# Hybrid decoder block on eight cores: order of the first loads, of the low halves' products, and two sums of squares

**Trace summary.** One profiled execution on the slowest core, in us unless ns is written; L12 is line 12 of the kernel. 1 busy time (PEld: TensorE's weight loads), 2 busy tenths in 40 slices (PEclk: granted clock), 3 DMA queues, 4 the chain that ended last, 5 costly groups with the idle time before them and its releaser, 6 DMA issues.

```text
span 419.0 us, 5225 instructions; the slowest of 8 cores (414.9 to 419.0 us)
## 1 busy us (share of the span) xinstructions
PE 408.5 (97%) x1962; PEld 340.8 (81%) x1962; DVE 305.4 (73%) x335; ACT 241.3 (58%) x270; POOL 8.9 (2%) x24
## 2 busy tenths in 40 slices
PE   6999999999999999999999999999999999999994
PEld 6888878888888898888888888889878788889883
DVE  1894246685869956889897445474889999989793
ACT  3991143444558825585655135454777698767762
POOL 2000002100000001000000000000000000000000
PEclk9899999999999999999999999999999999999998
DMA  7981114455756527765565154576999999999931
GB/s 182 323 298 51 52 50 119 150 190 177 228 192 222 185 92 185 270 224 193 190 199 163 38 200 152 200 256 220 321 335 314 338 341 321 332 342 320 328 148 50
DMA packets 25000, 88.97 MB, mean 212 GB/s; under 512 B 2960, under 2 KB 3088, under 8 KB 24976
## 3 DMA queue, kind: packets, MB, share of 16 engines
q1 hardware_dynamic: 23760, 85.21, 61.3%
q0 software_dynamic: 928, 3.15, 2.5%
q10 hardware_dynamic: 288, 0.28, 0.2%
HBM read 88.10 MB, written 0.53 MB: 212 GB/s over the span
## 4 chain that ended last, share of the span: by engine, by line
PE 94%; DVE 2%; DMA 2%; ACT 1%; issue 0%; ACTq 0%; DVEq 0%
PE proj L1496 15%; PE proj L1498 14%; PE proj L1500 14%; PE proj L1445 6%; PE proj L1447 6%; PE proj L1449 6%; PE proj L1364 3%; PE proj L1365 3%; PE proj L1366 3%; PE ps_b L1542 3%; DMA vecs<-vectors 2%; PE ps_b L1365 2%; PE ps_a L1365 2%; PE ps_b L1364 2%; PE ps_a L1364 2%; PE ps_b L1366 2%
## 5 line engine op out<-in xcount | busy, mean ns | idle before, releaser
L530 ACT CAST w_hi<-raw 128x1024 fp32r<-128x1024 f32 x79 | 82.5, 1048 | 91.8 <-PE proj L1500 43.1
L803 DVE TENSOR_TENSOR w_lo<-raw,w_hi 128x1024 fp32r<-128x1024 f32 x79 | 95.8, 1221 | 47.0 <-ACT w_hi L530 46.6
L803 DVE TENSOR_TENSOR late_split<-late_raw,late_split 128x1024 fp32r<-128x1024 f32 x31 | 37.4, 1219 | 3.6 <-ACT late_split L530 3.6
L1445 PE MATMUL proj<-h_hi,w_hi 128*128 128x512 f32 x112 | 35.9, 402 | 0.0
L530 ACT CAST late_split<-late_raw 128x1024 fp32r<-128x1024 f32 x31 | 32.3, 1053 | 4.9 <-DMA late_raw<-w_stream 4.5
L1447 PE MATMUL proj<-h_lo,w_hi 128*128 128x512 f32 x112 | 34.6, 390 | 0.0
L1449 PE MATMUL proj<-h_hi,w_lo 128*128 128x512 f32 x112 | 34.6, 390 | 0.0
L1496 PE MATMUL proj<-w_hi,h_hi 128*128 128x512 f32 x96 | 30.0, 394 | 0.0
L1498 PE MATMUL proj<-w_lo,h_hi 128*128 128x512 f32 x96 | 29.6, 390 | 0.0
L1500 PE MATMUL proj<-w_hi,h_lo 128*128 128x512 f32 x96 | 29.6, 389 | 0.0
L803 DVE TENSOR_TENSOR w_lo<-raw,late_split 128x1024 fp32r<-128x1024 f32 x23 | 27.8, 1218 | 0.0
(11 more groups left out here) (305 smaller groups left out, 820.2 us busy)
## 6 DMA issues: line engine op xcount, KB each, us to landing
raw<-w_stream SPq DMA_DIRECT2D x102, 512.0 KB, 4.6
late_raw<-w_stream SPq DMA_DIRECT2D x51, 512.0 KB, 8.7
x_apart<-x_t SPq DMA_DIRECT2D x4, 512.0 KB, 14.0
raw<-x_t SPq DMA_DIRECT2D x3, 512.0 KB, 10.5
raw<-x_t SPq DMA_DIRECT2D x2, 256.0 KB, 6.1
spatial<-w_spatial POOLq DMA_DIRECT2D x1, 512.0 KB, 4.8
hgrn_g<-rows POOLq DMA_DIRECT2D x1, 512.0 KB, 5.5
mixed<-rows POOLq DMA_DIRECT2D x1, 512.0 KB, 5.7
```

The source lines that it names most:

```text
L530: nc.scalar.copy(w_hi[h][:], raw[slot][:]).then_inc(w_hi_ready, 1)
L803: nc.vector.tensor_tensor(lo[:], src[:], f32(hi[:]), ALU.subtract).then_inc(w_lo_ready, 1)
L1445: nc.tensor.matmul(halved(out, b), hi, halved(h_hi[:, k, :], b), start=(k == 0), stop=False)
```

**Timings so far.**

| what | value |
| --- | --- |
| time, median of 3 runs (lowest to highest) | 423.55 us (422.69 to 423.62) |
| the profiled execution: time, span of its slowest core (5) | 420.78 us, 419.0 us |
| spans of cores 0, 1, 3, 5, 6 | 418.1 to 419.0 us, granted TensorE clock 0.991 to 0.993 |
| spans of cores 2, 4, 7 | 414.9 to 415.8 us, granted clock 0.998 to 0.999 |
| granted clock from 10 to 12 us | core 5: 0.54; core 2: 1.00 |
| first product of V0 starts | core 5: 9.71 us; core 2: 7.20 us |
| TensorE busy on core 5 | 408.5 us, 97% of the span |
| all waits of TensorE over the span, core 5 | 2.6 us for `h_hi` (first product of V0), 1.1 us before the warm-up, 0.6 us for `w_hi` (in gu0) |
| share of the chain that ended last | TensorE 94%, VectorE 2%, DMA 2%, ScalarE 1% |
| ScalarE and VectorE busy, core 5 | 241.3 us (58%), 305.4 us (73%) |

**Computes.**

```python
h = rms_norm(x, norm_mix_g)
u, v, q, f_logit, i_val, g_out, gate_a, gate_b = split(h @ w_in)      # each 1024 x 1024
y_a = gmlp_spatial_gating(gelu(u), gelu(v), ...) @ w_branch_a
o = hgrn2_chunkwise(q, f_logit, i_val, lb)                            # needs f and i of all earlier tokens
y_b = (rms_norm_per_head(o) * silu(g_out)) @ w_branch_b
x = x + (sigmoid(gate_a) * y_a + sigmoid(gate_b) * y_b) @ w_out
gate, up = split(rms_norm(x, norm_ffn_g) @ w_gate_up, [2816])
x = x + (silu(gate) * up) @ w_down
return rms_norm(x, norm_final_g)
```

**Patch.** It moves the first half of w's first tile from ScalarE's DMA queue to the head of SyncE's, so that `vecs` alone is on ScalarE's. x's first tile is loaded and split in three parts (256, 256 and 512 columns) for two of 512; 10 warm-up products are made for 14. In nearly all tiles the product by `w_lo` comes last and has its own wait. In gu5 two products 256 wide become one 512 wide. The sum of squares over the partitions is made in fp32r of a high and a low half. The mean square of x1 comes from ScalarE's Square with a running sum, not from VectorE's bn_stats.

```diff
+def products(unit, s):
+    if unit == f"gu{NGU - 1}":
+        return [(k, 2 * GU_LAST * i, 2 * GU_LAST, 0) for i, k in enumerate((2 * s, 2 * s + 1))]
+    return pieces(unit, s)
...
-FIRST_SPLITS = [("w0", 0), ("x0", 0), ("x0", 1), ("w0", 1), ("x", 1), ("x", 2), ("w", 1), ("x", 3), ("x", 4), ("w", 2),
+X0_CUTS = [0, 2 * P, 4 * P, T]
+X0_PARTS = len(X0_CUTS) - 1
+FIRST_SPLITS = [("w0", 0), ("x0", 0), ("x0", 1), ("x0", 2), ("w0", 1), ("x", 1), ("x", 2), ("w", 1), ("x", 3), ("x", 4), ("w", 2),
...
-STREAM = FIRST_SPLITS[1:] + [("w", _t) for _t in range(FIRST, N_TILES)]
+STREAM = FIRST_SPLITS + [("w", _t) for _t in range(FIRST, N_TILES)]
...
-WARM_UP = 14
+WARM_UP = 10
...
+            def square_x1(b):
+                act.wait_ge(x1_ready, b + 1)
+                if b:
+                    act.wait_ge(x1_squared, b)
+                nc.scalar.activation(squares_x1[:], halved(resid, b), ACT.Square, accum_out=x1_sums[:, b:b + 1]
+                                     ).then_inc(x1_squared, 1)
...
-            act.dma_start(halved(raw[raw_slot(0)], 0), halved(w_stream[0], 0)).then_inc(w0_loaded[0], 16)
             act.dma_start(vecs[:], vectors).then_inc(vec_loaded, 16)
...
             square_x(KC - 1)
+            nc.scalar.copy(ones_r[:], ones[:])
+            act.wait_ge(ssq_step, KC - 1)
+            nc.scalar.copy(ssq_hi[:], ssq[:]).then_inc(ssq_hi_ready, 1)
...
                 elif at == ("wo", 5):
                     split_x1(0)
+                    square_x1(0)
                 elif at == ("gu0", 1):
                     split_x1(1)
+                elif at == ("gu0", 2):
+                    square_x1(1)
...
-            def row_stats(b):
-                dve.wait_ge(x1_ready, b + 1)
-                nc.vector.bn_stats(stats[:, b, :], halved(resid, b)).then_inc(bn_step, 1)
...
             add_squares(KC - 1)
+            dve.wait_ge(ssq_step, KC - 1)
+            dve.wait_ge(ssq_hi_ready, 1)
+            nc.vector.tensor_tensor(ssq_lo[:], ssq[:], f32(ssq_hi[:]), ALU.subtract).then_inc(ssq_lo_ready, 1)
...
# own_tile (TensorE); product() of the V units and forget_step are reordered in the same way
-                wait_tile(t)
+                wait_hi(t)
...
-                parts = pieces(unit, s)
+                parts = products(unit, s)
...
                     for c, w, half in mine:
-                        nc.tensor.matmul(out[:, H * half:H * half + w], a, lo[:, c:c + w], start=False, stop=False)
-                    for c, w, half in mine:
-                        last = nc.tensor.matmul(out[:, H * half:H * half + w], b, hi[:, c:c + w], start=False,
-                                                stop=(k == last_k))
+                        nc.tensor.matmul(out[:, H * half:H * half + w], b, hi[:, c:c + w], start=False, stop=False)
+                wait_lo(t)
+                for k, c, w, half in parts:
+                    last = nc.tensor.matmul(out[:, H * half:H * half + w], stationary(unit, k)[0], lo[:, c:c + w],
+                                            start=False, stop=(k == last_k))
                 last.then_inc(tiles_done, 1)
...
                 for b in range(2):
-                    last = nc.tensor.matmul(halved(ps_a, b), ones[:], halved(ssq, b), start=True, stop=True)
+                    nc.tensor.matmul(halved(ps_a, b), ones_r[:], halved(ssq_hi, b), start=True, stop=False)
+                for b in range(2):
+                    last = nc.tensor.matmul(halved(ps_a, b), ones_r[:], halved(ssq_lo, b), start=False, stop=True)
```

More of the change, by code:

```diff
@@ L265, in build @@
         small_ve, small_r, small_t = (sb(n, [P, HB]) for n in ("small_ve", "small_r", "small_t"))
-        x2_sums = sb("x2_sums", [P, 2])
+        x1_sums, x2_sums = sb("x1_sums", [P, 2]), sb("x2_sums", [P, 2])
         inv_ffn = sb("inv_ffn", [P, 1])
@@ L294, in build @@
         values = sb("values", [P, KC, H])
-        squares_tail = v_norm
+        squares_x1, squares_tail = silu0, v_norm
         ssq, squares0, squares1 = overlay(("ssq", [P, T], F32), ("squares0", [P, T], F32), ("squares1", [P, T], F32))
+        ssq_lo, ssq_hi = overlay(("ssq_lo", [P, T], F32R), ("ssq_hi", [P, T], F32R))
         rms_ve, rms_t = squares0, squares1
@@ L322, in build @@
         qry = sb("qry", [P, HEADS, P])
+        (ones_r,) = overlay(("ones_r", [P, P], F32R))
         s_gate = sb("s_gate", [P, D])
@@ L342, in build @@
         raw_loaded = [sem(f"raw_loaded{i}") for i in range(X_SLOT + KC - X_APART)]
-        x0_loaded = [sem("x0_loaded0"), sem("x0_loaded1")]
+        x0_loaded = [sem(f"x0_loaded{i}") for i in range(X0_PARTS)]
         w0_loaded = [sem("w0_loaded0"), sem("w0_loaded1")]
@@ L353, in build @@
             sem("h_hi_ready"), sem("h_lo_ready"), sem("sq_ready"), sem("ssq_step"))
+        ssq_hi_ready, ssq_lo_ready = sem("ssq_hi_ready"), sem("ssq_lo_ready")
         root_step, root_guess = sem("root_step"), sem("root_guess")
@@ L387, in build @@
             sem("silu_ready"), sem("act_ready"), sem("act_turned"), sem("act_hi_ready"), sem("act_lo_ready"))
+        x1_squared = sem("x1_squared")
         ms_ready, x2_ready, x2_squared = sem("ms_ready"), sem("x2_ready"), sem("x2_squared")
@@ L402, in halved, with part @@
             return ap[:, H * b:H * b + H]
+        def part(ap, b):
+            return ap[:, X0_CUTS[b]:X0_CUTS[b + 1]]
         def heads_of(b):
@@ L444, in _ @@
                 if kind == "x0":
-                    sp.dma_start(halved(raw[RAW_PLACE["x", 0][0]], t), halved(x_t[:, 0, :], t)).then_inc(x0_loaded[t], 16)
+                    sp.dma_start(part(raw[RAW_PLACE["x", 0][0]], t), part(x_t[:, 0, :], t)).then_inc(x0_loaded[t], 16)
                     continue
@@ L453, in _ @@
                     sp.wait_ge(sq_ready, before[1] + 1)
-                    sp.wait_ge(h_lo_ready, before[1] + 2)
+                    sp.wait_ge(h_lo_ready, before[1] + X0_PARTS)
                 elif before:
@@ L539, in split_x0 @@
                 act.wait_ge(x0_loaded[b], 16)
-                nc.scalar.activation(halved(h_hi[:, 0, :], b), halved(raw[RAW_PLACE["x", 0][0]], b), ACT.Copy,
+                nc.scalar.activation(part(h_hi[:, 0, :], b), part(raw[RAW_PLACE["x", 0][0]], b), ACT.Copy,
                                      scale=vecs[:, V_MIX, 0:1]).then_inc(h_hi_ready, 1)
@@ L568, in read_values @@
                     act.wait_ge(sq_ready, KC)
-                    act.wait_ge(h_lo_ready, KC + 1)
+                    act.wait_ge(h_lo_ready, KC - 1 + X0_PARTS)
                 for c in READ_ACT[half]:
@@ L813, in split_x0 @@
                 dve.wait_ge(h_hi_ready, b + 1)
-                nc.vector.scalar_tensor_tensor(out=halved(h_lo[:, 0, :], b), in0=halved(raw[RAW_PLACE["x", 0][0]], b),
-                                               scalar=vecs[:, V_MIX, 0:1], in1=f32(halved(h_hi[:, 0, :], b)),
+                nc.vector.scalar_tensor_tensor(out=part(h_lo[:, 0, :], b), in0=part(raw[RAW_PLACE["x", 0][0]], b),
+                                               scalar=vecs[:, V_MIX, 0:1], in1=f32(part(h_hi[:, 0, :], b)),
                                                op0=ALU.mult, op1=ALU.subtract).then_inc(h_lo_ready, 1)
             def split_x(k):
-                dve.wait_ge(h_hi_ready, k + 2)
+                dve.wait_ge(h_hi_ready, k + X0_PARTS)
                 nc.vector.scalar_tensor_tensor(out=h_lo[:, k, :], in0=raw[RAW_PLACE["x", k][0]][:],
@@ L868, in read_values @@
                     dve.wait_ge(sq_ready, KC)
-                    dve.wait_ge(h_lo_ready, KC + 1)
+                    dve.wait_ge(h_lo_ready, KC - 1 + X0_PARTS)
                 for c in READ_DVE[half]:
@@ L1088, in add_residual @@
                                         ).then_inc(x1_ready, 1)
-            def row_stats(b):
-                dve.wait_ge(x1_ready, b + 1)
-                nc.vector.bn_stats(stats[:, b, :], halved(resid, b)).then_inc(bn_step, 1)
             def row_mean_square():
[L1097 to L1101, removed]
+                dve.wait_ge(x1_squared, 2)
+                nc.vector.tensor_scalar(small_t[:, 0:1], x1_sums[:, 0:1], 1.0 / D, EPS, ALU.mult, ALU.add
+                                        ).then_inc(ms_ready, 1)
                 dve.wait_ge(ms_ready, 1)
-                nc.vector.tensor_scalar(small_ve[:, 0:1], small_t[:, 0:1], EPS, None, ALU.add).then_inc(root_step, 1)
+                nc.vector.tensor_scalar(small_ve[:, 0:1], x1_sums[:, 1:2], 1.0 / D, small_t[:, 0:1], ALU.mult, ALU.add
+                                        ).then_inc(root_step, 1)
             def ffn_norm():
@@ L1123, in hidden @@
                     dve.wait_ge(act_turned, j - 1)
-                nc.vector.scalar_tensor_tensor(out=[act0, act1][j % 2][:, 0:w], in0=proj_of(unit)[:, H:H + w],
+                nc.vector.scalar_tensor_tensor(out=[act0, act1][j % 2][:, 0:w], in0=proj_of(unit)[:, w:2 * w],
                                                scalar=inv_ffn[:], in1=[silu0, silu1][j % 2][:, 0:w],
@@ L1235, in _ @@
                     split_x1(1)
```

(25 more changed lines are left out.)

**Forecast.** TensorE, busy 97% of the span, was taken to bound the kernel. 423.55 - 4.2 - 0.8 - 0.3 = 418.2 us, set to 418.0 for cores with worse starts; range 415.2 to 420.4.

**After the run.** Run time went down by 0.77%.

Seven runs of each kernel on one chip gave a median of 420.02 us (418.78 to 421.28) after the change, and 422.69 us (421.84 to 423.62) before. The ratio is 0.9923, 95% interval 0.9899 to 0.9946: faster by 0.8%, or about 3.3 us. In some executions the cores of one die or of both run at a lower clock and end some per cent later; the ratios leave those out.

The account below looks back on a forecast made before the run.

Parts of the forecast that it names:

- 4.2 (start): Start of V0: step k=1 starts near 12.8 us, not 17.04, on the slowest core; gain 4.2 us.
- 0.8 (sum of squares): Sum of squares on TensorE: 1.72 us in four passes becomes four fp32r products, 0.9 us; gain 0.8 us.
- 0.3 (gu5): In gu5, 48 products at 0.12 us become 24 at 0.227 us; gain 0.3 us.
- a little more: Whole kernel: cores whose start was worse in the timed runs may win more, so 418.0 us for 418.2.
- A gap too short to cost the clock: Before V0: the first product starts near 6.1 us, after too little idle time to lower TensorE's clock.
- The 0.6 us wait in gu0 stays: In gu0: TensorE's 0.6 us wait for a high half stays, though VectorE loses 1.6 us of work.
- Later stages shift with TensorE, as their loads wait for slots that it frees: Stages after the start: they move earlier along with TensorE; no separate size was given.
- The forecast's rival: At V0: x's tiles land later, fewer warm-up products halve the clock, each step stalls; about 424.8 us, chance of slower 0.02.

Follow-up runs that it names:

- second comparison: The changed kernel run again as it is, against the kernel before, on the chip of the first follow-ups: ratio 0.9897 (0.9854 to 0.9940), three executions.

**Why the prediction was right in its direction and too large in its size.**

The forecast was a gain of 5.5 us, from 423.55 to 418.0, as 4.2 (start) + 0.8 (sum of squares) + 0.3 (gu5) and a little more. Measured were 420.02 us, 3.3 us (0.8%) below the 422.69 us of the kernel before in the same comparison, and 1.0% in a second comparison. 420.02 lies inside the stated range, near its upper end of 420.4. That the kernel before itself took 0.9 us less than the 423.55 us that the forecast started from helped a little: 0.9923 of 423.55 would be 420.3.

**The main cause of the gain is the start, as forecast.** The first product of V0 waited for the gain vector, which landed at 8.8 us behind 256 KB of weights on its queue. With it alone on the queue TensorE's first product starts at 5.1 to 6.0 us on all cores (7.2 to 9.7 before), and the stretch near 1.2 GHz (granted clock 0.54 and 0.61 from 10 to 14 us on the slowest core) is gone in the traced execution. With only the start changed the kernel took 0.9938 of the time before, 2.6 us less; with all but the start, 0.9957, 1.8 us less. Which of the start's three edits pays was not separated; the traces point to the vector's queue. The start works mainly on the cores that set the time. The best core before began V0's second step (k=1) at 12.7 us and the slowest at 16.9; with the whole change the range was 11.4 to 14.6. In the kernel before, the slowest core's mean granted clock was 0.993 or less in 14 of 17 executions; with the start alone changed, in none of six.

**The size of the start was put too high.** The forecast said that k=1 waits for x's second tile, that the bytes ahead of that tile stay the same, and that k=1 so starts near 12.8 us. x's second tile was issued 0.96 us later (3.13 for 2.17 us), after the added transfers on the same queue, and landed at 10.0 to 13.3 us (mean 11.9) for 9.5 to 11.8 (mean 10.6). k=1 started at 13.7 us on the slowest core: a gain of 3.3 us against the 17.04 of the chain of waits, not 4.2, and of 3.1 us at the first product of F0. The sum left out the later issue: it is as long as the difference of the two landings in the traces of the slowest cores (12.42 for 11.46 us). The landing is not set by the bytes ahead alone. With the loads behind it held back until it had landed, it came at 9.5 us in the mean: they take a share of its bandwidth. That kernel as a whole still took 0.9962 of the time before, longer than the changed one, as the tiles held back came late for the next steps. The Trainium skill (DMA: Bandwidth & Descriptors, section Queues, rings and completion order) says that a DMA engine takes descriptors in ring order but that a later one may finish its write first, so that completion follows no queue order. No run here shows the order in which the writes ended; 9.5 us against 11.9 shows the share that the later loads took, not the mechanism.

**"A gap too short to cost the clock" held for the first product, not in every execution for the second step.** In the traced execution the waits at k=1 left the clock at 1.00. But in five of the seven timed executions of the first comparison the slowest core's mean granted clock was 0.987 to 0.993. Where it fell there was not traced. In one traced execution with the same start, of the kernel in which a single silu was moved, core 4 waited 2.3 us for x's second tile and its clock then stood at 0.50 from 14 to 16 us.

**The sum of squares held.** 1.72 us became 0.93 us, as forecast (0.8 us). The Trainium skill (FP8 and Floating Point Precision, section TensorE Precision Notes) gives float32 four passes through the array. The trace agrees: 0.86 us for a 512-wide product against 0.23 in fp32r, a factor of 3.7.

**"The 0.6 us wait in gu0 stays" failed.** It vanished in every profile that had the low halves last and the mean square moved. The trace of the kernel before has the reason (timeline, core 5): ScalarE stood idle for VectorE's row statistics (1.6 us of work, two bn_stats of 0.69 us the longest part), and split the weight tile that TensorE waited for only behind them.

```profile
329.35 0.20 ACT L560 ACTIVATE small_r<-small_ve 128x1 f32<-128x1 f32 x1 [0.81 <-DVE small_ve L1103]
329.46 1.03 ACT L530 CAST w_hi<-late_raw 128x1024 fp32r<-128x1024 f32 x1
330.55 0.70 PE L1496 MATMUL proj<-w_hi,x_hi 128*128 128x512 f32 x2 [0.64 <-ACT w_hi L530]
```

After the change ScalarE makes the same `small_r` without a wait. That points to the moved mean square; the two edits were not tried apart. gu0 to down took 62.3 to 62.7 us on cores without a late wait, against 63.6 to 63.7 before. Of these 1.3 us gu5 gave 0.3 as forecast (from its first product to down's 5.74 us became 5.46, the latter on a core without a wait). The rest, 1.0 us, lies in gu0 and the start of gu1: 0.64 is this wait, and about 0.4 more in the products around it was not traced further.

**"Later stages shift with TensorE, as their loads wait for slots that it frees" held for the start and failed for the rest.** On the slowest core of the traced execution this is the largest miss. From about 290 us on the DMA runs at its limit (share near 1.00, 316 to 338 GB/s in windows of 20 us), and TensorE reaches down early only if the stream does. On the slowest core it was ready for down 4.2 us sooner, but the product that frees down's PSUM buffer ended 0.3 us sooner. Before, that product had ended 2.07 us ahead of its use; now TensorE waited 1.9 us for it, and 0.7 us for a low half in gu4. The loads did wait for slots, but a slot freed sooner did not bring the tile sooner: the late tiles took 16.3 to 16.9 us from issue to landing (median of a core) on the four cores that waited longest, for 11.7 to 13.4 us before. In four profiles of kernels with the late parts as changed (the changed kernel twice, all but the start, x's third tile held back) 16 of 32 cores waited at down's first tile, for 0.2 to 1.9 us; in the 16 cores of the kernel before and of the one with the start alone, none did. With the start alone the forecast held: from F0 to the end every core took 364.2 to 364.7 us, as before, so the earlier start was kept whole. What uses up the slack is the other part of the change; which of its edits was not tried. From F0 to the end the change wins 2.3 us where nothing waits (361.8 for 364.1 us), and on the slowest core of the changed kernel nothing (365.2). That it is the late stream which causes it is read from the traces, the times to landing and ScalarE waiting for a tile; the stream was not relieved in an experiment. Moving ScalarE's silu ahead of the splits gave 0.9894 and 0.9893, for 0.9897 without: no gain that can be measured. A trace shows one reason: VectorE stands in order behind the same tiles.

The forecast's rival, that x's tiles come later and V0 stalls at each step at half the clock, to 424.8 us, was half true: the second step waited, 0.9 to 2.2 us on seven cores, and the first for up to 1.4 us on some, while the later steps did not wait. The difference between the two comparisons (0.8% and 1.0%) goes with the clock: the slowest core's mean was 0.993 or less in five of seven executions of the first and in none of the three of the second. How much of it is the clock and how much the late waits stays open, as only one execution of each was traced.

**What to carry to other kernels.**

Put the smallest load that gates the first product on a queue of its own, and then look at the load that gates the second step: loads issued behind it slow it as well as those ahead. When the slowest core sets the time, a change that only cures bad starts is worth its effect on the worst core, not on the median one. Before counting on a shift of later stages, find the stage in which the DMA share is 1.00 and measure how many microseconds its products have to spare: here an earlier start passed through that stage whole, but shorter work was in part paid back, through engines that work in order behind a late tile.

**What the runs showed that was not expected.**

An idle time of the same length did not always cost the clock. Before, 2.6 us idle ahead of V0 were followed by a granted clock of 0.54; on another core, in the kernel with all but the start changed, 2.6 us were followed by 1.00:

```profile
8.00:10.00 2.00, 1.44 (x6) 1.00 1.00 232
10.00:12.00 2.00, 2.00 (x10) 1.00 0.94 303
```

while its core 5, after 3.4 us idle, ran near 1.2 GHz until about 15 us:

```profile
8.00:10.00 2.00, 0.20 (x1) 0.63 0.96 240
10.00:12.00 2.00, 2.00 (x5) 0.50 1.00 328
12.00:14.00 2.00, 2.00 (x6) 0.50 1.04 309
```

And the landing of one load, the same bytes issued at the same moment, differed by 3.3 us from core to core (10.0 to 13.3 us) in one execution. With the new start, too, one length of wait had two outcomes: 2.2 us for x's second tile left core 0 of the changed kernel at 1.00, and 2.3 us in the kernel with a silu moved were followed by 0.50.
